# A hybrid decoder trunk on eight cores: the sample's denominators by one matmul of 256 columns, and its short gate projections as one group in the order of work

**Trace summary.** How to read it: one execution, slowest core, us unless ns; L and a number is a source line. 1 busy time by engine, 2 the same in 40 slices (tenths; PEclk the granted TensorE clock), 3 DMA queues, 4 the chain that set the end, 5 groups by cost and what they waited for, 6 DMA issues and landing times.

```text
span 2996.0 us, 56159 instructions; the slowest of 8 cores (2973.9 to 2996.0 us)
## 1 busy us (share of the span) xinstructions
PE 2886.6 (96%) x18308; PEld 1574.8 (53%) x18308; DVE 1302.5 (43%) x2691; ACT 1154.8 (39%) x2198; POOL 1227.6 (41%) x1298
## 2 busy tenths in 40 slices
PE   7999999998799999999999999999999999999999
PEld 3566576655355555555555555455545555554554
DVE  4524535343353255245325523552454246425533
ACT  5325335342442253235325422532352254225321
POOL 3532543434173335326432642443264317333542
PEclk9999999999899999999999999999999999999999
DMA  9655656889936446444644545744444453535442
GB/s 186 109 97 97 110 105 114 149 153 169 190 64 124 78 82 121 83 74 77 123 79 78 107 82 122 159 94 78 85 82 96 83 103 64 107 69 99 82 90 67
DMA packets 72568, 309.54 MB, mean 103 GB/s; under 512 B 17120, under 2 KB 31456, under 8 KB 42976
## 3 DMA queue, kind: packets, MB, share of 16 engines
q0 software_dynamic: 45024, 263.34, 49.7%
q1 hardware_dynamic: 27264, 42.61, 4.8%
HBM read 557.96 MB, written 19.15 MB: 193 GB/s over the span
## 4 chain that ended last, share of the span: by engine, by line
PE 88%; DVE 3%; issue 3%; DMA 2%; ACT 2%; POOL 1%; DVEq 0%; SPq 0%; ACTq 0%; POOLq 0%
PE ps L848 52%; PE ps L1018 13%; PE ps L1031 8%; PE ps L986 4%; PE ps L949 4%; DMA yp<-tmp 2%; PE ps L908 1%; PE ps L939 1%; PE ps L859 1%; PE ps L884 1%; DVE xnT L1192 1%; POOL bt L1428 1%; DVE tmp L1178 1%; PE ps L997 1%; PE ps L932 1%
## 5 line engine op out<-in xcount | busy, mean ns | idle before, releaser
L848 PE MATMUL ps<-xnT,ring 128*128 128x384 bf16 (+5 forms) x9888 | 1890.0, 338 | 40.0 <-DVE MBR L1344 14.7
L848 PEld LDWEIGHTS ps<-xnT,ring 128*128 128x128 bf16 x9888 | 927.4, 98 | 819.2 <-issue 116.4
L1352 DVE SCALAR_TENSOR_TENSOR tmp<-tmp,ps 128x384 f32<-128x384 f32 (+3 forms) x552 | 321.5, 583 | 839.5 <-ACT tmp L1160 572.5
L1160 ACT ACTIVATE tmp<-ps,BGH 128x384 f32<-128x384 f32 (+3 forms) x552 | 333.6, 604 | 827.4 <-PE ps L848 816.0
L1428 POOL TENSOR_TENSOR bt<-PA,home 128x512 bf16<-128x512 f32 x296 | 368.5, 1269 | 99.8 <-ACT PA L1103 99.0
L1486 POOL TENSOR_TENSOR tmp<-tmp 128x384 f32<-128x384 f32 (+3 forms) x184 | 193.0, 1049 | 523.7 <-DVE tmp L1352 523.6
L1379 POOL DMA_DIRECT2D ring<-wp x240 | 135.7, 566 | 605.9 <-PE ps L1031 231.4
L1031 PE MATMUL ps<-MBR,ring 128*128 128x384 bf16 (+3 forms) x1472 | 277.9, 338 | 2.7 <-POOL MBR L1486 2.7
L1486 POOL TENSOR_TENSOR MBR<-tmp 128x384 bf16<-128x384 f32 (+3 forms) x184 | 194.0, 1054 | 199.9 <-DVE tmp L1352 197.9
L1045 ACT ACTIVATE tmp<-ps 128x384 f32<-128x384 f32 (+3 forms) x200 | 99.3, 497 | 341.4 <-PE ps L848 338.9
L1031 PEld LDWEIGHTS ps<-MBR,ring 128*128 128x128 bf16 x1472 | 141.4, 98 | 117.6 <-issue 4.1
(11 more groups left out here) (108 smaller groups left out, 2369.1 us busy)
## 6 DMA issues: line engine op xcount, KB each, us to landing
ring<-wp POOLq DMA_DIRECT2D x132, 1024.0 KB, 8.7
ring<-wp POOLq DMA_DIRECT2D x96, 1152.0 KB, 9.0
ring<-wp POOLq DMA_DIRECT2D x12, 512.0 KB, 5.2
home<-xp SPq DMA_DIRECT2D x32, 192.0 KB, 5.5
yp<-tmp SPq DMA_DIRECT2D x32, 192.0 KB, 5.3
home<-xp SPq DMA_DIRECT2D x16, 256.0 KB, 7.8
home<-biasall SPq DMA_DIRECT2D x4, 1024.0 KB, 25.0
sko<-ck SPq DMA_DIRECT2D x4, 960.0 KB, 8.7
```

What stands on the lines that cost most here:

```text
L848: mm = pe.matmul(out, w[:, k, c0:c0 + nc_], xnT[:, k, cols], start=(k == 0), stop=(k == NCH - 1))
L1160: act.activation(TMPS[tg.index][:, 0:tl.n], PSB[psg.index][:, 0:tl.n], AF.Tanh, bias=BGH[:, bcol:bcol + 1], scale=0.5).then_inc(up("tgh", ...
L1352: dve.scalar_tensor_tensor(tg[:, 0:n], tg[:, 0:n], 1.0, PSB[it["psa"].index][:, 0:n], op0=ALU.add, op1=ALU.mult).then_inc(up("tg", key), 1)
```

**Timings so far.**

| | us |
|---|---|
| median of 3 runs | 2996.83 (2995.58 to 3003.17) |
| profiled execution, its own time | 2997.65 |
| its span on the slowest core (core 6) | 2996.0 |
| spans of the 8 cores | 2973.9 to 2996.0 |
| mean granted TensorE clock of the cores | 0.990 to 0.996 |

**Reference program.**

```python
def _attn_sample(q, k, v, cache_k, cache_v, sinks):
    kk = jnp.concatenate([cache_k, k], axis=1)      # 128 cached keys, then 8 new ones
    vv = jnp.concatenate([cache_v, v], axis=1)
    ...
    out = _sink_attend(q, kk, vv, dist, valid, sinks)

def _sink_attend(q, k, v, dist, valid, sinks):
    ...
    e = jnp.exp(s - mx)
    prob = e / (e.sum(axis=-1, keepdims=True) + jnp.exp(sink - mx))
    return jnp.einsum("...kgqs,...skd->...qkgd", prob.astype(v.dtype), v)
```

**Change tried.** It does two things. In the sample's `att_out` the sixteen short denominator matmuls of each parity become one of 256 columns, which reads the same exponentials in the order (n, c, t) and writes them into columns ordered (c, n, t), in runs of 8; and the denominators now come ahead of the numerators. In the `za` stage the sample's four projections count as one: `long` gets an argument `counts`, and only the last of the four counts and issues what is due.

```diff
-    def long(self, step):
+    def long(self, step, counts=True):
         step()
+        if not counts:
+            return
         self.i += 1
         self.upto(lambda due, tag: due <= self.i)
...
                             it, step = silu_step("za", Tile(tl.t, tl.c0 + bi * 128, ["S"]), c, "pas")
-                            weave.long(step)
+                            weave.long(step, counts=c == 3)
...
                         for par in range(2):
                             tp = dict(tile_position=(0, 64)) if par == 1 else {}
-                            for which in range(2):
-                                oap = pso[64 * par:64 * par + 64, 256 * which:256 * which + 256].rearrange("p (c q) -> p c q", c=2)
-                                pe.matmul(oap, Ve[:, slot + 1, kv, 0:64] if which == 0 else ONESB[:, 0:64], new[:, par::2, :],
-                                          start=True, stop=False, skip_group_check=True, **tp)
-                                for nn in range(NSEQ):
-                                    mm = pe.matmul(oap[:, :, nn * TS:(nn + 1) * TS], CV[:, nn, pr] if which == 0 else ONESB[:, 0:64],
-                                                   old[:, nn, par::2, :], start=False, stop=(nn == NSEQ - 1), skip_group_check=True, **tp)
+                            sums = pso[64 * par:64 * par + 64, 256:512]
+                            pe.matmul(sums.rearrange("p (c q) -> p c q", c=2), ONESB[:, 0:64], new[:, par::2, :],
+                                      start=True, stop=False, skip_group_check=True, **tp)
+                            pe.matmul(sums.rearrange("p (c n t) -> p n c t", c=2, t=TS), ONESB[:, 0:64], old[:, :, par::2, :],
+                                      start=False, stop=True, skip_group_check=True, **tp)
+                            oap = pso[64 * par:64 * par + 64, 0:256].rearrange("p (c q) -> p c q", c=2)
+                            pe.matmul(oap, Ve[:, slot + 1, kv, 0:64], new[:, par::2, :], start=True, stop=False, skip_group_check=True, **tp)
+                            for nn in range(NSEQ):
+                                mm = pe.matmul(oap[:, :, nn * TS:(nn + 1) * TS], CV[:, nn, pr], old[:, nn, par::2, :],
+                                               start=False, stop=(nn == NSEQ - 1), skip_group_check=True, **tp)
```

**Outcome.** Run time stayed within half a per cent, down by 0.34%.

The changed kernel is faster by a third of a per cent: a ratio of 0.9966 to the kernel before, with a 95% interval of 0.9952 to 0.9981; the median is 2987.24 us, against 2996.2 us for the kernel before in the same set of runs. Forecast were 2986.5 us, 10.3 us less. A second set, on the chip of the first experiments, gave the same 0.9966 (0.9954 to 0.9979). Some runs of every kernel here were disturbed and much longer; the ratios leave them out, and no median of a set with many of them is used.

What follows compares the result with a forecast made beforehand. TensorE was taken to bound the kernel, its matmuls busy for 96% of the span. Part one's 6.2 us plus part two's 4.1 us made 10.3 us less, 2986.5 us, with a range of 2984.0 to 2991.5.

Steps and rivals of the forecast that it cites:

- Part one: Sample att_out: long denominator matmuls replace the shorts, saving 0.77 us for each att_out, 6.2 us in all.
- the overlap: In att_out, last three shorts run beside the other parity's first matmul; gain 0.74 us if lost, 0.80 if passed on.
- The disputed term: Price of each added 256-column denominator matmul in att_out: taken as 0.11 us, with 0.25 and 0.48 as dearer cases.
- Rival B: In att_out the long matmul pays for its runs of 8: 2988.8 us at 0.25 each, 2992.7 at 0.48; chance 0.17.
- the estimate by the Trainium skill's floor of about 25 ns between starts: Removed sixteen att_out shorts worth 0.40 us, part one some 4.6 us, the whole 8.7 instead of 10.3.
- Who is behind it: After att_out, VectorE's chain feeding GpSimd's products might make TensorE wait at T14; at worst 0.04 us lost.
- The worst case of 0.04 us at T14: If block 14's product did not move, transpose T14 could start at 1974.73 while TensorE arrives at 1974.69.
- Part two: In the za stage, counting four short projections as one gains 1.03 us a layer, 4.1 us for four.
- the new wait of 0.22 us before z3: Fourth sample projection in za waits 0.22 us for p19's bank, freed by VectorE's SiLU of block 19.
- the old waits: In za, transposes T18 and T19 waited 0.24 and 1.01 us, put down to the order with short projections.
- Rival C: The order in za gives nothing back, through a longer z3 wait or one before the merge: 2990.6 us; chance 0.13.
- Rival D: The long matmul in att_out is far worse than the shorts: at 1.5 us each, 3008.8 us; chance 0.03.

Runs made afterwards that it cites:

- the run that fills it: The changed kernel with the count on the third sample projection, so transpose T17 stands ahead of z3; ratio 0.9963 to the kernel before.
- the order alone: The kernel before with only the four sample projections counted as one, the sixteen short denominator matmuls kept; ratio 0.9989 to the kernel before.

**Why the prediction was right.**

**TensorE bounds these stretches.** Shown: each edit alone shortens the distance between layers by what it takes out of TensorE (1.63 us for 1.58, 1.03 for 1.03), on every core, and nothing of it is lost up to the end of the span (10.6 us for both).

**Part one.** Forecast 0.77 us for an `att_out`, measured 0.79: the overlap passed on whole, the upper end. The disputed term, the long matmul, was put at 0.11 us by the nearest row and is 0.11. Rival B is dead: with its writes in one run the matmul takes the same time. The rule of the Trainium skill that spoke for B (Advanced Engine Details and Errata, "PSUM Cachelines") is not borne out for runs of 8 columns; its milder clause, that pairs of neighbours should be contiguous, is not contradicted, since runs of 8 keep pairs together. And the estimate by the Trainium skill's floor of about 25 ns between starts (TensorE: Matmul & The Clock Gate, "Wait — 56ns, not 53.3ns?"), 8.7 us in all, was the poorer one: extra shorts on one half of the columns cost 0.032 us each.

**Who is behind it.** The worst case of 0.04 us at T14 did not come; there were 0.58 us to spare. The prediction let the chain to block 14's product stand still as its worst case. It came 0.65 us earlier, seen from the first matmul of the first `att_out`: 10.73 us behind it before (1962.56 to 1973.29), 10.08 after. Most of that is a wait of VectorE for the second `att_out` in the kernel before, which is gone after:

```profile
1969.49 0.61 DVE L1234 TENSOR_SCALAR sm<-ps,SE 128x128 f32<-128x128 f32 x2 [0.56 <-PE ps L932]
```

So of the cover of 1.50 us before (T14 at 1976.23, possible at 1974.73) 0.92 were used up, not all. That this was the place to watch was right: with another 1.46 us taken out, and the product no earlier, it became a wait of 0.88.

**Part two.** 2.24 us as worked out, the new wait of 0.22 us before z3 included, and its cause, p19's bank, is shown by the end of the SiLU that frees it and by the run that fills it. That the old waits came from the order and not from slow products is shown by the order alone removing them. Rival C is dead: the layers keep all 1.03 us, and the stretch up to the end 4.1.

**The sum.** 8 x 0.79 + 4 x 1.03 = 10.4 us for 10.3 forecast; the traces show 10.6 from the first scores to the end, and the ratio of 0.9966 means 10.2 us. That the ratio comes so near is in part luck, since its interval is some 4 us to either side; the traces decide. Rival D needed a long matmul seven times its price. That the whole lies so near the 0.3% was right too: by their ratios either part alone stayed below it (0.27% and 0.11%).

**What to carry to other kernels.**

Price an operation that the trace doesn't have by its nearest row, with bounds, and then follow the saved time to the next engine that could be late. Its cover can be read off ahead, as the time from when a product allows its reader to start to when the reader does start: 1.50 us here. Less the time that is saved this gives the worst case; where the product comes earlier too, more of the cover is left, here 0.58 us. Lags that count steps go wrong where the steps are short; count by what the waiting engine needs. When a change is near the noise of the run, measure the distance between two equal points of the program in the trace: it repeated to 0.3 us over the cores where the interval of the changed kernel's ratio was 4 us to either side.

**What the runs showed of the hardware.**

Two matmuls on different halves of the columns (64 each) run beside each other when they stand near one another in the program; up to three matmuls were overtaken in these traces. Pairs of 256 columns start every 0.11 us, and 32 shorts take 0.59 us in place of 1.02. I had expected this of the shorts only, not of the long ones. The Trainium skill (TensorEngine Tiling (Array Packing), "Key Properties") says that different tiles can run weight loads and matmuls in parallel; the trace agrees, and adds that the order of issue decides whether it happens: sixteen and sixteen gave three shorts of overlap.

TensorE's granted clock fell to 1.2 GHz at the end of some stretches of short matmuls of 3.48 us (four of eight on core 6), without an idle moment before it, and 8 matmuls of 512 columns then took 3.25 us in place of 1.83. In the kernel before, with its `att_out` of 2.46 us, and in the changed one the granted clock is 1.00 on every core from the first scores to the last. What in the stretch sets it off was not tried apart.
